# Order of work in the first block's mixing stages and norm heads, two table loads, filler matmuls and the last output square

**Profiler page.** The page is one execution under the profiler, slowest core; times in us unless marked ns, Lnnn a source line. Parts: engine busy times, 40 slices in busy tenths (PEclk is TensorE's granted clock), DMA queues, the critical chain, the costliest instruction groups (busy, mean ns, idle before and its releaser), DMA issues. The chain is left out here.

```text
span 2902.1 us, 35718 instructions
## 1 busy us (share of the span) xinstructions
PE 2833.4 (98%) x14586; PEld 2396.8 (83%) x14586; DVE 1762.6 (61%) x2639; ACT 1127.9 (39%) x1684; POOL 150.1 (5%) x172
## 2 busy tenths in 40 slices
PE   9989999999899999999989999999999999999999
PEld 7648888888468888889956999999999975788887
DVE  6668866677678767766666565335534137664563
ACT  5255424443445424342255333223323236543342
POOL 0101000010110000100020100000010002100001
PEclk9999999999999999999999999999999999999999
DMA  5203242243122242325610111121121121222322
GB/s 206 109 15 109 98 134 103 94 132 121 46 73 85 94 140 101 121 106 206 229 48 30 59 66 66 56 73 61 61 60 62 66 96 53 74 102 85 112 84 84
DMA packets 84180, 269.95 MB, mean 93 GB/s; under 512 B 9264, under 2 KB 12208, under 8 KB 83632
## 3 DMA queue, kind: packets, MB, share of 16 engines
q1 hardware_dynamic: 84016, 267.66, 26.8%
HBM read 265.52 MB, written 2.10 MB: 92 GB/s over the span
## 5 line engine op out<-in xcount | busy, mean ns | idle before, releaser
L1006 PE MATMUL PS<-HH,WH 128*128 128x512 f32 (+1 forms) x3032 | 998.2, 366 | 7.8 <-ACT RSTD L521 1.8
L1006 PE MATMUL PS<-HH,WL 128*128 128x512 f32 (+1 forms) x3032 | 991.6, 364 | 0.0
L1006 PE MATMUL PS<-HL,WH 128*128 128x512 f32 (+1 forms) x3032 | 991.3, 364 | 0.0
L851 DVE TENSOR_TENSOR WL<-STAGE,WH 128x1024 fp32r<-128x1024 f32 (+2 forms) x420 | 482.5, 1150 | 491.4 <-ACT WH L845 491.1
L845 ACT ACTIVATE WH<-STAGE 128x1024 fp32r<-128x1024 f32 (+2 forms) x420 | 407.5, 973 | 625.7 <-DMA STAGE<-in_w_down 275.1
L1006 PEld LDWEIGHTS PS<-HH,WH 128*128 128x128 f32 x3032 | 558.2, 188 | 80.4 <-issue 4.0
L1006 PEld LDWEIGHTS PS<-HL,WH 128*128 128x128 f32 x3032 | 559.1, 188 | 65.6 <-issue 2.2
L1006 PEld LDWEIGHTS PS<-HH,WL 128*128 128x128 f32 x3032 | 559.1, 188 | 64.1
L1006 PE MATMUL PS<-GH,WL 128*128 128x512 f32 (+1 forms) x880 | 294.7, 367 | 0.0
L1006 PE MATMUL PS<-GH,WH 128*128 128x512 f32 (+1 forms) x880 | 294.7, 367 | 0.0
L1006 PE MATMUL PS<-GL,WH 128*128 128x512 f32 (+1 forms) x880 | 294.7, 367 | 0.0
(11 more groups left out here) (230 smaller groups left out, 2478.8 us busy)
## 6 DMA issues: line engine op xcount, KB each, us to landing
STAGE<-in_w_up SPq DMA_DIRECT2D x176, 512.0 KB, 3.2
MODBUF<-in_w_mod SPq DMA_DIRECT2D x96, 512.0 KB, 4.1
STAGE<-in_w_in SPq DMA_DIRECT2D x84, 512.0 KB, 3.3
STAGE<-in_w_down SPq DMA_DIRECT2D x64, 384.0 KB, 3.1
STAGE<-in_w_down SPq DMA_DIRECT2D x64, 320.0 KB, 2.9
STAGE<-in_w_out SPq DMA_DIRECT2D x32, 512.0 KB, 4.5
BM<-in_na_bias SPq DMA_DIRECT2D x24, 256.0 KB, 2.5
CR<-in_const_ret SPq DMA_DIRECT2D x2, 1152.0 KB, 5.2
```

The lines of the kernel that those rows point to most:

```text
L851: dve.tensor_tensor(WL[unit.slot][:, 0:size], STAGE[unit.slot][:, 0:size], WH[unit.slot][:, 0:size].bitcast(F32), ALU.subtract).then_inc(w ...
L1006: ins = pe.matmul(self.acc(tile, col, tn), w[:, c:c + P], r[:, k, t0:t0 + tn], start=(k == 0 and m == 0), stop=(k == seg.kc - 1 and m == 2))
```

**Old kernel.**

- time, median of 3 runs: 2902.73 us (2902.14 to 2902.93)
- the profiled execution: its time / its span: 2903.92 us / 2902.1 us
- TensorE matmul busy: 2833.4 us (98%)
- VectorE busy: 1762.6 us (61%)
- ScalarE busy: 1127.9 us (39%)
- GpSimd busy: 150.1 us (5%)
- mean granted TensorE clock: 0.995 of full speed

**Reference program.**

```python
def first_block(x, ...):
    for l in range(DEPTH):                       # DEPTH = 2
        h = rmsnorm(x, g_pre_mix[l])
        y = token_mixer(h, w_in[l], ...)         # projections, mLSTM + sliding-window attention, w_out
        x = x + rmsnorm(y, g_post_mix[l])
        h = rmsnorm(x, g_pre_ffn[l])
        y = conv_ffn(h, w_up[l], ffn_conv_w[l], w_down[l])
        x = x + rmsnorm(y, g_post_ffn[l])
    return x

def rmsnorm(x, g):
    return x * rsqrt(mean(x * x, -1) + EPS) * g

# sliding-window attention: 8 heads, blocks of 128 queries, each sees its own and the previous 128 keys
s = einsum('bnqkgd,bnskd->bnkgqs', qb, kk) * (D ** -0.5)      # masked to the band, a sink added to the softmax
# mLSTM: 4 heads of 128 values, C @ weights in chunks of 128

def second_block(x, ...):                        # per layer:
    yx, yc = mixing_layer(ax @ w_in[l], ac @ w_in[l], ...)    # pooling, neighborhood attention, retention
    h = h + mx[2] * (yx @ w_out[l])
    h = h + mx[5] * conv_ffn_2(modulate(rmsnorm_2(h, norm2_g[l]), mx[3], mx[4]), ...)
```

**Modification.** Six edits. (1) In a step of mix1, TensorE issues the mLSTM sums before `mixed` instead of behind it, and the scores before `turn` instead of behind it; VectorE masks unit a+1 before it stores unit a-1's row and normalises unit a. (2) In the head that scales and adds the rows (`GainHead`), VectorE adds row c before it scales row c+1, and makes the low part of row c in the same turn instead of one turn later. (3) The last output tile of the two w_out products of the first block is squared by ScalarE out of PSUM; VectorE copies it to Y behind that. (4) The 24 filler matmuls behind each sum of squares become 20. (5) The table load at the end of the second block's input projection moves to the start of the attention block behind it. (6) The 10 filler matmuls at the end of that attention block become 5.

```diff
             def dve(self, dve):            # GainHead
                 if self.gain:
                     self.first.wait(dve)
                     scale_y(dve, self.gain, 0)
-                    for c in range(DC + 1):
+                    for c in range(DC):
+                        dve.wait_ge(y_scaled.sem, y_scaled.at(self.y0 + c + 1))
+                        dve.tensor_tensor(X[:, c, 0:SEQ], X[:, c, 0:SEQ], Y[:, c, :], ALU.add).then_inc(added.sem, 1)
                         if c + 1 < DC:
                             scale_y(dve, self.gain, c + 1)
-                        if c < DC:
-                            dve.wait_ge(y_scaled.sem, y_scaled.at(self.y0 + c + 1))
-                            dve.tensor_tensor(X[:, c, 0:SEQ], X[:, c, 0:SEQ], Y[:, c, :],
-                                              ALU.add).then_inc(added.sem, 1)
-                        if c:
-                            dve.wait_ge(added.sem, added.at(self.y0 + c))
-                            self.low(dve, c - 1)
+                        dve.wait_ge(added.sem, added.at(self.y0 + c + 1))
+                        self.low(dve, c)
...
+            def direct(self, tile):
+
+                return tile.seg.squares and tile.seg.out_dve is to_y and tile.t == tile.seg.n - 1
...
-                    if seg.squares:
+                    if self.direct(tile):
+                        self.wait_acc(act, tile)
+                        seg.sums.act(act, t, self.whole(tile), n)
+                    elif seg.squares:
                         act.wait_ge(acc_free.sem, acc_free.at(tile.n + 1))
                         seg.sums.act(act, t, seg.squares(t), n)
...
                 elif seg.out_dve:
+                    if self.direct(tile):
+                        dve.wait_ge(sq_done.sem, sq_done.at(seg.sums.done + seg.sums.n))
                     self.wait_acc(dve, tile)
                     seg.out_dve(dve, t, tile.ps[:, tile.col:]).then_inc(acc_free.sem, 1)
...
                         if seg.squares:
                             seg.sums.mean(pe, seg.tokens)
-                            idle(pe, 24, 3)
+                            idle(pe, 20, 3)
...
                     for s in steps:        # mix1, TensorE
                         a = s - LAG
                         if s >= U:
                             idle(pe, 2, 2)
-                        if 1 <= a <= U:
-                            mixed(a - 1)
                         if s < U:
                             summed(s)
                             if s % 2:
                                 weights_summed(s)
+                        if 1 <= a <= U:
+                            mixed(a - 1)
+                        if 0 <= a < U - 2:
+                            scores(a + 2)
+                        if s % 2 and s + 1 < U:
+                            key_scores(s + 1)
                         if 0 <= a < U:
                             if s >= U:
                                 idle(pe, 2, 2)
                             turn(a)
-                        if 0 <= a < U - 2:
-                            scores(a + 2)
-                        if s % 2 and s + 1 < U:
-                            key_scores(s + 1)
                         prepare(s)
...
                         if s < U:          # mix1, VectorE
                             weigh(s)
-                        if 0 <= a < U:
-                            normed(a)
-                        if 1 <= a <= U:
-                            store_rows(a - 1)
                         for n in rotated_at.get(s - 1, ()):
                             rotated(n)
                         if 0 <= a + 1 < U:
                             masked_max(a + 1)
+                        if 1 <= a <= U:
+                            store_rows(a - 1)
+                        if 0 <= a < U:
+                            normed(a)
...
                 if tile.t == 7:            # PoolPrep, ScalarE
                     act.wait_ge(pool_step.sem, pool_step.at(self.counts["pool_step"]))
-                if tile.ends:
-                    act.preload_act_table_set(LOG_EXP)
...
-                    idle(pe, 10, 2)        # end of attention and retention
+                    idle(pe, 5, 2)
 
                 @b.scalar
                 def _(act):
+                    act.preload_act_table_set(LOG_EXP)
+
```

**After the run.** The edit hardly moved the run time (-0.16%).

| | before | after |
|---|---|---|
| median | 2902.39 us (18 runs) | 2897.36 us (18 runs) |
| range | 2899.85 to 2904.63 | 2896.01 to 2900.32 |
| profiled execution, span | 2902.1 us | 2895.4 us |

The ratio is 0.9984, 95% interval 0.9977 to 0.999: faster by 5.0 us, a quarter of the 21 us forecast, and outside the range.

What follows compares the result with a forecast made beforehand. TensorE (98% busy) was taken to bound the kernel, so only its idle time and fillers could be won. Terms of 12.5, 2.6, 1.3, 3.6 and 2 us made 22 us, 21 taken: 2882 us, range 2873 to 2893.

Steps and rivals of the forecast that it cites:

- this term of +3.6 us: Three gain heads: four fillers fewer and the first row's low part two operations earlier win 1.2 us each, 3.6 us together.
- mixing blocks: Mix1 blocks: the sums fill TensorE's wait for ScalarE's copy of the turned weights; 0.4 us a step, 32 steps, 12.5 us.
- attention boundaries: Two block boundaries at the attention: the moved table load wins 2.6 us, the shorter filler run at the end nothing.
- Table load: Ahead of two block boundaries: the 1.28 us load, moved, hides behind TensorE's first transposes; 2.6 us won.
- Shorter filler run at the attention's end: Attention's end: fewer fillers give nothing, as a barrier ends that wait.
- Last output square: The direct square takes one copy of 0.68 us out of two chains; 1.3 us won.
- Four fillers fewer: Norm heads: four fewer fillers are 1.0 us; half of that expected in each of four other norm heads, 2 us.

**Why the prediction was wrong.**

**The main cause: the new order of VectorE in the head that scales, adds and splits the rows.** I had counted it, with four fillers fewer, as 3.6 us won in three heads, since the low part of the first row comes two operations earlier. It does, and the first product starts 0.8 to 1.5 us earlier (0.3 to 0.8 us with this order alone). But the order holds for all eight rows. The low part of a row needs ScalarE's high part of the same row, which takes 0.81 us from the end of the add; the new order leaves VectorE one operation of 0.75 us to fill that time. VectorE waited 9.8 us at the low parts, against 1.3 us before, and the pitch of the rows rose from 1.93 to 2.31 us. TensorE eats a row in 2.04 us, so a product whose time TensorE had set became one that VectorE sets. Each of the three lost 1.9 us inside the rows and another 2.0 us at the tree of squares, which VectorE makes behind its rows and for which TensorE had not waited before. With only this order put back, the changed kernel took 2886.29 us instead of 2897.36; this order alone in the kernel before took 2911.25 us instead of 2902.49. So it costs 8.8 to 11.1 us by the medians; traced product by product the heads account for 9.2 to 9.5 us. The step that failed is this term of +3.6 us: I priced the first row and not the steady pitch. Without the order the gain is 16.2 us, and 2886.29 us lie inside the range of 2873 to 2893, but partly by luck: the mixing blocks gave 6.3 us less than their term and the attention boundaries 5.1 us more.

**Mixing blocks, 12.5 us forecast (0.4 us in 32 steps, which is 12.8).** The idea was that TensorE's sums fill its wait for the copied weights. Right mechanism, size off by half. Alone, this part gave 2896.33 us, 6.2 us. The 20.1 us that TensorE waited for the copied weights went almost wholly, as forecast, but I had let only 0.3 us in half the steps come back. What came back was about 0.5 us of waiting for the norm in 22 of 32 steps (10.5 us), and 7.3 us that I hadn't seen at all: the sums, now ahead of the mixed product, wait for weights that VectorE makes only behind the norm, up to 1.9 us where it also splits the next stage's weights. From the first to the last mixed product the steps went from 4.10 to 3.84 us in the mean in the first block, where some of it is the clock (granted 0.92 before, 0.96 after), and from 4.05 to 3.88 us in the second, where the clock was the same: 0.17 us a step against 0.4 forecast. That the sums on TensorE have to move was right: VectorE's order alone took 2905.53 us, with 21.8 us of the turn waiting for the norm.

**Table load, 2.6 us forecast.** This term, for moving the load off the path to the attention block, was right: TensorE's wait at the attention's start fell from 2.50 to 1.21 us, 1.29 us for a load of 1283 ns. The Trainium skill, "ScalarE: Activation LUTs", section "What ACT_TABLE_LOAD costs", gives about 1283 ns for the load and about 1380 ns of DRAIN beside it, 2.66 us for a switch. The load agrees with the trace to the nanosecond; the second part doesn't show here, as the load started 0.01 us behind the activation ahead of it and TensorE 0.36 us behind its end, and the wait fell by the load alone.

**Shorter filler run at the attention's end, nothing forecast.** Wrong. I took it that another engine ends the wait at that boundary. TensorE stood only 0.4 us there, with ten fillers as with five: it was the last to come, and 0.4 us is what this barrier cost the last comer. ScalarE's wait beside it, 1.90 us before, would have told: everybody waited for the fillers. Five fewer gave 1.1 us at each end. Table load and fillers together make 4.8 us. With a stretch at the lower clock gone in each of the two attention blocks, about 1.5 us each, both boundary edits alone gave 7.7 us (2894.42 us); the clock was in no term of the forecast.

**Last output square, 1.3 us forecast.** Near, as far as is shown: with all changes but the head's order, the first products behind the two gain heads with such a square started 0.5 and 0.7 us earlier, and that behind the third, which has none, 0.0 us. This square was not run alone, and the four fillers fewer may have a share in the two.

**Four fillers fewer.** I counted 2 us in four other norm heads. Three gave 0.0 us and one 0.9 us: where the data behind the fillers come later than their end, a shorter run gives nothing. At one of the three TensorE now stood 0.92 us waiting for VectorE's low part, where before it had gone on without a wait. The gain head without a direct square won nothing with four fillers fewer either, as long as its order was the old one.

**The sum.** The parts measured alone are -6.2, -7.7 and +8.8 us, with about -1.2 for the squares and -0.9 for the fillers read from the traces: -7.2 us, against -5.0 us measured for all. The changed kernel's profile has a stretch at the lower clock in the first attention block, about 1.5 us, that the boundary edits alone did not have; whether the medians differ by it is not shown, and the rest stays open. The forecast had -21.

**To carry to other kernels.**

An order inside a loop has two prices: when the first item is ready, and how long the loop's pitch is. Work out the pitch of every engine in it (here 1.93, 2.04 and 2.31 us), and keep at least as much work between a producer on another engine and its consumer as the round trip lasts. At a barrier, the engine with the shortest wait is the one that everybody waited for, so look at the others' waits before calling its work free. And when a wait of TensorE is to be filled by moving its work, follow where each moved item's own input comes from.

**What the runs showed of the hardware.**

Stretches at the lower clock come and go with small shifts in time. At the start of an attention block TensorE had stood idle for 2.50 us before the change, and the granted clock over the next five us was 0.66 of full speed, a mix of the two levels 1.2 and 2.4 GHz; with the wait at 1.21 us it was 1.00. The four kernels with the table load in its old place have eight such starts, behind 2.3 to 2.5 us of idle time: six at 0.66 to 0.70, two at 1.00. The four with the load moved have eight behind 1.0 to 1.2 us, all at 1.00. So the longer wait alone does not decide it. One of the two exceptions is the first attention block with only VectorE's mixing order changed, behind 2.50 us (windows view, columns as above):

```profile
1458.00:1463.00 5.00, 4.43 (x24) 2.70 (x24) 2.67 (x4) 1.75 (x4) 2.81 (x3) 1.00 0.72 245
```

In the first of the two attention blocks the changed kernel got such a stretch a little later instead:

```profile
1472.00:1476.00 4.00, 3.73 (x11) 2.15 (x12) 3.93 (x9) 2.53 (x6) 0.00 (x0) 0.57 0.01 2
```

It won 2.5 us in that attention block, and 3.9 us in the other, which had no such stretch; with the boundary edits alone both blocks won 3.9 to 4.0 us, and with VectorE's mixing order alone the first won 1.6 us with nothing in it changed. So one stretch is worth about 1.5 us, and with differences of this size between two single profiles, one has to look at the clock first. The two levels are as in the Trainium skill, "TensorE: Matmul & The Clock Gate", section "What's actually happening", which has 1.2 GHz as the idle state that activity releases. The rows agree in part: the stretches at the start of an attention block all followed the longer idle time, but two of the eight longer ones were followed by none. What decides whether one comes stays open.
